# A decoder layer on one core: q/k/v projection by seven block products in place of eight, with other chains at the router and at the end

### Which function is being tuned?

```python
y = rmsnorm(h, norm_mix_g)
u, v_gm, qkv, z, a, bb = split(y @ w_in)            # q, k, v: 3 x 512 columns
out_a = gmlp_chunk_mixer(u, v_gm, ...)              # u * (W_s v + b), chunks of 128
q, k, v = split(silu(causal_dwconv(qkv, conv_w)))   # 4 taps
q, k = l2norm(q), l2norm(k)
out_b = rmsnorm(gated_delta_rule(q, k, v, g, beta)) * silu(z)
h = h + concat(out_a, out_b) @ w_out
# 32 experts, top 4 of a biased router, tokens sorted by expert, clamped SwiGLU
h = h + moe_ffn(rmsnorm(h, norm_ffn_g), router_w, router_b, ...)
return rmsnorm(h, final_norm_g)
```

### What was edited?

The q/k/v projection takes 256 columns at a time in six rounds. The contraction, the columns and the tokens are each cut in two, and the round is computed as seven products of half-size blocks (each four 512-column matmuls) from sums of blocks. GpSimd makes the sums of the weights, VectorE the sums of the activations (once) and of the products. The squares go from GpSimd to ScalarE, the gain of z is applied tile by tile.

In the mixers the first level of the inversion takes its starting matrix from the product on VectorE times a factor that GpSimd prepares, so that the transposes of `lower` go. The normalised rows go from two GpSimd passes to one pass of ScalarE; the gain `norm_ffn_g` is applied when an expert's rows are transposed. At the last pair the ranks, the transposes and the residual are put in another order, and the order of the experts is computed on 32 x 32 numbers and spread by one matmul. In the experts the norms of the first finished tiles move into the last expert's loop.

```diff
+            def weight_sums(u):
+                a11, a12, a21, a22 = w_part(u, 0, 0), w_part(u, 1, 0), w_part(u, 0, 1), w_part(u, 1, 1)
...
+                v.tensor_tensor(sA[0], a21, a22, ALU.add).then_inc(S("sum"), 1)
+                v.tensor_tensor(sA[1], sA[0], a11, ALU.subtract).then_inc(S("sum"), 1)
+                v.tensor_tensor(a21, a11, a21, ALU.subtract).then_inc(S("sum"), 1)
+                v.tensor_tensor(sA[2], a12, sA[1], ALU.subtract).then_inc(S("sum"), 1)
...
-            for c in range(KT):
-                pool.wait_ge(S("silu", c % 2), c // 2 + 1)
-                for hf in range(2):
-                    cell = qkvT[:, c, 512 * hf:512 * (hf + 1)]
-                    v.tensor_tensor(usq[:, 2 * c + hf, :], cell, cell, ALU.mult).then_inc(S("usq"), 1)
...
-            for c in range(12):
-                for hf in range(2):
-                    for k in range(KT):
-                        last = t_.matmul(bank(2 * s + hf), wq[w][:, k, s * P:(s + 1) * P],
-                                         yT[:, k, 512 * hf:512 * (hf + 1)], start=(k == 0), stop=(k == KT - 1))
...
+            def product(u, p, left, right):
+                to = bank((7 * u + p) % 6)
+                for k in range(KH):
+                    last = t_.matmul(to, left[:, k, :], right[:, k, :], start=(k == 0), stop=(k == KH - 1))
+                last.then_inc(S("prod"), 1)
...
+            for u in range(6):
+                product(u, 0, w_part(u, 0, 0), y_part(0, 0))
+                product(u, 1, w_part(u, 1, 0), y_part(1, 0))
+                if u == 0:
+                    gate(TT - 1)
...
+                    pe.wait_ge(S("t_sums"), 4)
+                product(u, 2, sA[1], tB[1])
+                if 1 <= u <= 4:
+                    square_sums(2 * u - 1)
+                product(u, 3, w_part(u, 0, 1), y_part(0, 1))
+                product(u, 4, sA[0], tB[0])
+                if 1 <= u <= 4:
+                    square_sums(2 * u - 2)
+                product(u, 5, w_part(u, 1, 1), tB[2])
+                product(u, 6, sA[2], y_part(1, 1))
...
+            for u in range(6):
+                combine(u, 1, first[:, lo], second[:, lo])
+                conv(2 * u, 0, 512)
+                combine(u, 2, first[:, hi], second[:, lo])
+                combine(u, 3, second[:, hi], first[:, hi])
+                combine(u, 4, first[:, hi], first[:, hi])
+                if 1 <= u <= 4:
+                    normalise(2 * u - 1)
+                combine(u, 5, second[:, lo], second[:, hi], ALU.subtract)
+                combine(u, 4, second[:, hi], second[:, hi])
+                conv(2 * u + 1, 0, SEQ)
+                combine(u, 6, first[:, hi], first[:, hi])
+                conv(2 * u, 512, 512)
+                if 1 <= u <= 4:
+                    normalise(2 * u - 2)
...
-                def lower(s):
-                    pe.wait_ge(S("LT", s), i + 1)
-                    for h in range(H):
-                        last = t_.transpose(bank(4 * s + 2)[:, h * P:(h + 1) * P], LT[s][:, h * P:(h + 1) * P], ident)
...
-            def h_norm(i, s):
-                rows = mixT[s].rearrange("p a b -> p (a b)")
-                v.tensor_scalar(rows, xh[s], small[:, 28 + s:29 + s], None, ALU.mult).then_inc(S("h2a", s), 1)
-                v.tensor_tensor(rows, rows, ffn_g[:], ALU.mult).then_inc(S("h2_ready", s), 1)
+            def h_norm(i, s):
+                act.wait_ge(S("h_rs", s), i + 1)
+                a.activation(mixT[s].rearrange("p a b -> p (a b)"), xh[s], ACT.Copy, scale=small[:, 28 + s:29 + s]
...
-            lists(last, 0)
-            h_norm(last, 1)
-            lists(last, 1)
+            for s in range(2):
+                lists(last, s)
...
-            project(i, 1, 1, range(4, KT))
+            project(i, 1, 1, range(0, 5))
             ranks(i, 0)
-            pe.wait_ge(S("h_ready", 1), i + 1)
+            project(i, 1, 1, range(5, KT))
             pe.wait_ge(S("hT_sb", 0), i + 1)
...
+            last_columns(1, (2, 3))
...
+            def tiles_between(m):
+                if m == 5:
+                    tile_mean(0, 0)
+                if m == 6:
+                    for t in range(2):
+                        tile_scale(t, 0)
```

More of the change, by code:

```diff
@@ L145, in program, with w_part, y_part @@
         cacc = [cut(1024, tmp0 + 2056 + 1024 * s) for s in range(2)]
-        usq = cut(8192, 0).rearrange("p (u c) -> p u c", u=2 * KT)
+        HALF, KH = SEQ // 2, KT // 2
+        tB = [r3(cut(2048, 2048 * n), KH) for n in range(3)]
+        usq = [r3(cut(1024, 6144 + 1024 * s), 2) for s in range(2)]
+        sA = [r3(cut(512, big0 + 1024 * 11), KH), r3(cut(512, big0 + 1024 * 11 + 512), KH), r3(cut(512, big0 + 1024 * 10 + 512), KH)]
+        def w_part(u, k, s):
+            return wq[u % 2][:, KH * k:KH * (k + 1), P * s:P * (s + 1)]
+        def y_part(k, half):
+            return yT[:, KH * k:KH * (k + 1), HALF * half:HALF * (half + 1)]
         used[0] = work0
@@ L261, in _ @@
                 sp.dma_start(wq[u], w_in_v[:, :, Q0 + 256 * u:Q0 + 256 * (u + 1)]).then_inc(S("wq_in", u), 16)
[L262 to L265, removed]
+            for u in range(2, 6):
+                sp.wait_ge(S("prod"), 7 * (u - 1))
+                sp.dma_start(wq[u % 2], w_in_v[:, :, Q0 + 256 * u:Q0 + 256 * (u + 1)]).then_inc(S("wq_in", u % 2), 16)
         @block.gpsimd
@@ L347, in norm_roots @@
             def norm_roots(c):
+                s, u = c % 2, c // 2
                 for hf in range(2):
-                    act.wait_ge(S("uss", c % 2), c - c % 2 + hf + 1)
-                    a.activation(usq[:, 2 * c + hf, :], bank(4 + 2 * (c % 2) + hf), ACT.Ln, bias=cst[:, C_EPS:C_EPS + 1]
-                                 ).then_inc(S("uss_log", c % 2), 1)
+                    act.wait_ge(S("uss", hf), 2 * u + 1 + (1 - s))
+                    a.activation(usq[s][:, hf, :], bank(6 + hf), ACT.Ln, bias=cst[:, C_EPS:C_EPS + 1]
+                                 ).then_inc(S("uss_log", hf), 1)
@@ new lines, in norm_roots, with silu_half, silu_second @@
+                    last = a.activation(usq[s][:, hf, :], usq[s][:, hf, :], ACT.Exp, scale=-0.5)
+                last.then_inc(S("urs", s), 1)
+            def silu_half(u, hf):
+                act.wait_ge(S("cacc", 0), 2 * u + hf + 1)
+                half = slice(512 * hf, 512 * (hf + 1))
+                a.activation(qkvT[:, 2 * u, half], cacc[0][:, half], ACT.Silu).then_inc(S("silu", 0), 1)
+            def silu_second(u):
+                act.wait_ge(S("cacc", 1), u + 1)
+                a.activation(qkvT[:, 2 * u + 1, :], cacc[1], ACT.Silu).then_inc(S("silu", 1), 1)
@@ new lines, in squares @@
+            def squares(c):
+                s, u = c % 2, c // 2
+                if u:
+                    act.wait_ge(S("unit", s), u)
+                act.drain()
+                a.activation(usq[s].rearrange("p a b -> p (a b)"), qkvT[:, c, :], ACT.Square).then_inc(S("usq", s), 1)
+            act.wait_ge(S("xn"), TT)
+            act.wait_ge(S("gate_done"), 8)
+            for u in range(6):
+                act.wait_ge(S("prod"), 7 * u + 1)
+                if u:
+                    act.wait_ge(S("cacc", 1), u)
+                a.activation(cb[1][:, CONV - 1:CONV - 1 + 512], bank(7 * u % 6), ACT.Copy).then_inc(S("p1_sb"), 1)
+                if u == 0:
+                    decay_exps()
+                else:
+                    silu_second(u - 1)
+                    if u <= 4:
+                        squares(2 * u - 1)
+                    silu_half(u - 1, 1)
+                    if u <= 4:
+                        squares(2 * u - 2)
+                silu_half(u, 0)
+                if 1 <= u <= 4:
+                    norm_roots(2 * u - 1)
+                    norm_roots(2 * u - 2)
+                if u == 5:
@@ L379, in _ @@
                     act.wait_ge(S("gc_ready"), 1)
+                    a.activation(sub_all[:], g_all[:], ACT.Exp)
                     a.activation(bx_all[:], gc_all[:], ACT.Exp).then_inc(S("ga_egc"), 1)
+            act.wait_ge(S("sum"), 24)
+            silu_second(5)
+            silu_half(5, 1)
         @block.tensor
@@ L409, in x_columns, with gate @@
                     last.then_inc(S("xT"), 1)
+            def gate(t):
+                pe.wait_ge(S("vn"), t + 1)
+                pe.wait_ge(S("gt_free"), t + 1)
+                for h in range(H):
+                    last = t_.matmul(bank(6)[:, h * P:(h + 1) * P], wsT[:, h, :], vn[:, h * P:(h + 1) * P],
+                                     start=True, stop=True)
+                last.then_inc(S("gate_ps"), 1)
             x_columns(0)
@@ L452, in _ @@
[L452 to L457, removed]
-                for hf in range(2):
-                    for k in range(KT):
-                        last = t_.matmul(bank(2 * s + hf), wq[w][:, k, s * P:(s + 1) * P],
-                                         yT[:, k, 512 * hf:512 * (hf + 1)], start=(k == 0), stop=(k == KT - 1))
[L462 to L470, removed]
```

(176 more changed lines are left out.)

165 lines of the change are left out of this document (81 added, 84 removed).

### Where does the old version spend its time?

How to read it: one execution, slowest core, us unless ns; L and a number is a source line. 1 busy time by engine, 2 the same in 40 slices (tenths; PEclk the granted TensorE clock), 3 DMA queues, 4 the chain that set the end, 5 groups by cost and what they waited for, 6 DMA issues and landing times.

```text
span 2389.2 us, 36378 instructions
## 1 busy us (share of the span) xinstructions
PE 2300.2 (96%) x14485; PEld 1929.9 (81%) x14486; DVE 710.5 (30%) x1644; ACT 367.0 (15%) x830; POOL 599.5 (25%) x802
## 2 busy tenths in 40 slices
PE   8999998999993999999999999999999999999996
PEld 4664446788772999999999999999887887878875
DVE  2123335455543116212222222222222221222223
ACT  2223543222220000011011111111000000000002
POOL 1112101234424211222223222223222222222222
PEclk9999999999996999999999999999999999999998
DMA  7000103011013966777778888889999999999995
GB/s 262 1 1 18 36 18 129 18 36 54 19 45 100 323 200 205 233 238 241 247 241 266 268 267 297 293 278 309 340 324 330 329 324 333 328 325 339 323 322 202
DMA packets 374914, 505.51 MB, mean 212 GB/s; under 512 B 12519, under 2 KB 288427, under 8 KB 374696
## 3 DMA queue, kind: packets, MB, share of 16 engines
q1 hardware_dynamic: 359848, 459.02, 57.5%
q0 software_dynamic: 14896, 44.14, 7.0%
HBM read 471.65 MB, written 34.13 MB: 212 GB/s over the span
## 4 chain that ended last, share of the span: by engine, by line
PE 65%; issue 1%; DVE 1%; DMA 1%; POOL 0%; DVEq 0%; POOLq 0%
PE ps L1501 42%; PE ps L1528 11%; PE ps L1513 9%; PE ps L1480 2%; PE ps L1489 1%; DMA arena<-h_dram,arena 0%; DVE arena L1720 0%; DMA arena<-list_dram 0%; POOL arena L1340 0%; POOL arena L1343 0%; POOL small L213 0%; POOL h_dram L1331 0%; DVE arena L1728 0%; DVE arena L1733 0%; DVE arena L1745 0%
## 5 line engine op out<-in xcount | busy, mean ns | idle before, releaser
L1501 PEld LDWEIGHTS ps<-arena 128*128 128x128 f32 x8192 | 1029.7, 191 | 8.9 <-issue 7.7
L1501 PE MATMUL ps<-arena 128*128 128x128 f32 (+15 forms) x8192 | 1035.7, 288 | 0.8 <-DVE arena L1642 0.8
L1666 DVE TENSOR_SCALAR arena<-ps,arena 128x128 f32<-128x128 f32 (+15 forms) x256 | 94.9, 371 | 1117.4 <-PE ps L1501 1117.0
L1340 POOL TENSOR_TENSOR arena<-arena 128x128 f32<-128x128 f32 (+15 forms) x256 | 132.6, 518 | 880.2 <-DVEq L1673 880.2
L1528 PE MATMUL ps<-arena 128*128 128x224 f32 (+14 forms) x1920 | 272.4, 303 | 0.0
L1412 ACT ACTIVATE arena<-arena 128x128 f32<-128x128 f32 (+15 forms) x256 | 83.6, 327 | 1219.1 <-DVE arena L1666 1219.1
L1528 PEld LDWEIGHTS ps<-arena 128*128 128x128 f32 x1920 | 270.1, 189 | 0.2
L1513 PE MATMUL ps<-arena 128*128 128x512 f32 x544 | 236.3, 592 | 0.0
L1513 PEld LDWEIGHTS ps<-arena 128*128 128x128 f32 x544 | 102.0, 190 | 122.0 <-issue 122.0
L435 PE MATMUL ps<-arena 128*128 128x384 f32 (+1 forms) x512 | 172.5, 496 | 3.3 <-DVEq L493 2.5
L460 PE MATMUL ps<-arena 128*128 128x512 f32 x384 | 166.6, 592 | 0.2 <-DVE ab L523 0.2
(11 more groups left out here) (242 smaller groups left out, 1555.7 us busy)
## 6 DMA issues: line engine op xcount, KB each, us to landing
arena<-in_exp_w_gu SPq DMA_DIRECT2D x256, 1024.0 KB, 7.8
arena<-in_exp_w_down SPq DMA_DIRECT2D x64, 2048.0 KB, 9.4
arena<-in_exp_b_down SPq DMA_DIRECT2D x17, 512.0 KB, 10.4
arena<-in_x SPq DMA_DIRECT2D x16, 512.0 KB, 9.2
arena<-in_w_in SPq DMA_DIRECT2D x8, 1024.0 KB, 7.1
h_dram<-arena SPq DMA_DIRECT2D x16, 512.0 KB, 2.8
arena<-in_w_out SPq DMA_DIRECT2D x1, 4096.0 KB, 14.3
arena<-h_dram SPq DMA_DIRECT2D x8, 512.0 KB, 8.0
```

The source lines that it names most:

```text
L1340: v.tensor_tensor(gmn[m % 2][:, 0:n], gmn[m % 2][:, 0:n], umn[m % 2][:, 0:n], ALU.mult).then_inc(S("gum", m % 2), 1)
L1501: last = t_.matmul(bank(m % 4)[:, q * CAP:q * CAP + n], wslot[g][:, k, 256 * q + c:256 * q + c + P], xT[:, k, 0:n], start=(k == 0), stop=( ...
L1666: v.tensor_scalar(gmn[r][:, 0:n], bank(m % 4)[:, 0:n], of[:, m:m + 1], LIMIT, ALU.add, ALU.min).then_inc(S("gmn", r), 1)
```

### How long did it take before?

| what | us |
|---|---|
| median of 3 runs | 2395.84 (2395.61 to 2397.44) |
| the profiled execution: its time | 2390.92 |
| its span | 2389.2 |
| PE busy in the span | 2300.2 (96%) |
| DVE, POOL, ACT busy | 710.5, 599.5, 367.0 |
| q/k/v stretch 192.00 to 378.20: PE, DVE, ACT, POOL busy | 185.95, 73.61, 81.69, 27.11 |
| mixers 384.60 to 758.10: PE, DVE, ACT, POOL busy | 335.39, 184.40, 92.73, 138.26 |
| experts 758.10 to 2368.90: PE busy | 1598.67 |
| end 2368.90 to 2389.20: PE, DVE busy | 0.00, 8.49 |

### Did it help?

Change in run time: -1.1%.

The changed kernel takes 2369.62 us (2367.14 to 2369.83, four runs), the kernel before 2396.12 us (2395.61 to 2397.44, four runs): a ratio of 0.9886, 95% interval 0.9869 to 0.9903. That is 26.5 us less. The table cuts both spans at the same events, read from the two timelines; the differences are rounded after subtracting.

What follows compares the result with a forecast made beforehand. TensorE was taken to bound the kernel where the projection changes, almost without waits. The terms -20.8 + 5 - 7 - 6 - 5 gave about -34 us: 2362 us, between 2353 and 2374.

Steps and rivals of the forecast that it cites:

- The products: q/k/v projection: one TensorE record in eight goes, -20.8 us; column sums and last differences cost 2, the projection's end about 3.
- GpSimd's sums of the weights: q/k/v projection: four GpSimd sums of about 1 us each per 256 columns, lying beside TensorE's work.
- The case in which TensorE would wait over 11 us a round: Six projection rounds: late bank adds eat the gain, time about 2430 us; slower had chance 0.02.
- that nothing happens ahead of the products: Token tiles before the q/k/v products: the sum held no term for this stretch.
- The mixers: Mixers: 32 transposes go (5.5 us), with parts of a 4.2 us wait and of 7.4 us at L844; together -7.
- The end of the router: Router's end: list writes no longer wait for two GpSimd passes, -4; next columns no longer behind ranks, -2.
- The planning of the experts' order: Router's end: the planning on VectorE was already hidden behind the list writes; no term in the sum.
- The end: Kernel's end: VectorE still scales tiles after TensorE stops; last half would run at about 2369.5 instead of 2374.95, -5 us.

### Why was the prediction right, and which steps missed?

The kernel became faster as forecast, and 2369.62 us lies between 2353 and 2374 us, but the forecast of 2362 us was 7.6 us too low. The main cause of the gain is that TensorE, which bounds the q/k/v projection, computes seven block products in place of eight: that stretch fell from 179.0 to 160.3 us, the largest single term. The second cause is the end of the router, 34.3 to 22.5 us. Putting the whole first block of the kernel before into the changed kernel gave 2378.65 us, and the changed block without its late start 2362.6 us: 16.05 us between them. As it stands, with the late start, the changed block is worth 9.0 of the 26.5 us (2378.65 - 2369.62); the other 17.5 come from behind it.

- **The products, forecast as -20.8 us, 2 us of them given back at the start of the stretch and 3 at the end: right.** It measured -18.7 and +2.8. VectorE is busy 109.3 of the 160.3 us, and TensorE waits 0.8 us: the sums free their banks in time. GpSimd's sums of the weights, forecast as about 1 us each, took 1.27 to 1.64 and stayed hidden. The case in which TensorE would wait over 11 us a round did not come; a gain of 34 us over six rounds would have been eaten at 5.7 us a round already.
- **The step that failed: that nothing happens ahead of the products.** The sum had no term for the token tiles. There GpSimd was given a wait for the gain of z ahead of its loop, for a load that lands at about 31 us. The second tile's root, which stands behind this wait in GpSimd's program, came at 31.32 us, TensorE stood 6.05 us for it, and the products began at 206.3 instead of 199.2 us. With this one wait moved to the first use of the gain the kernel took 2362.6 us, 7.0 less: nearly the whole distance to the forecast. The added work itself cost nothing there.
- **The mixers, forecast as -7 us: mis-sized, and one row of it read in the wrong place.** They gave 2.9. The forecast put together 5.5 us of transposes with parts of two waits, of 4.2 and 7.4 us. The 32 transposes in front of the first level of the inversion went. In the timeline of the kernel before, four transposes take about 0.44 us of TensorE in steady work (405.39 to 405.83), so the 32 are worth 8 x 0.44 = 3.5 us; the busy time of their group, 5.5 us, also counts the tails of each four and the low clock of the first ones. In the first pair the wait of 4.2 us did not go: VectorE is behind there, busy 4.85 of 5 us from 386 to 391 us, and TensorE waits at other instructions (1.8, 1.4 and 0.7 us up to 420 us). The wait of 7.4 us is not one of the mixers: 6.9 us of it lie behind the last product of the output projection, in the end of the router. The clock moves this stretch by as much as the change: the kernel before loses some 1.8 us where the granted clock is 0.91 from 580 to 600 us, (1 - 0.91) x 20, and the changed kernel nothing of the kind; in the first 55.4 us it is the other way, 0.94 before and 0.91 after, 1.7 us. So of the 2.9 us the change's own share is not told apart from the clock.
- **The end of the router, forecast as -6 us: the mechanism was right and the size half.** It gave 11.9. TensorE's wait for the choice of the experts, which the forecast had put to the mixers, fell here from 6.9 to 2.4 us, and one of 0.9 us came in its place. Two things were left out. The two passes in which GpSimd normalised the last tiles' rows do not only delay its list writes, they also hold up VectorE, which the choice of experts runs on; with these passes put back into the changed kernel the stretch was 32.3 us and the kernel took 2379.02 us. And with the wait ahead of it, TensorE's clock had fallen: in the kernel before the granted clock is 0.50 while the second logits run, the lower of its two levels, 1.2 GHz, after 3.5 us of idling and 1.2 more, and they take 3.62 us; after, 0.79 in that stretch, and 2.23 us. With the old order of ranks, transposes and residual put back, and the rows still normalised by ScalarE, the stretch was 28.4 us.
- **The planning of the experts' order, forecast as hidden: right.** With the long chain of VectorE put back the kernel took 2369.87 us.
- **The end, forecast as -5 us: mis-sized.** It gave 2.3. VectorE scales tiles earlier, but the stores of these tiles then begin before the last gather, and it lands 7.85 us after its issue instead of 4.3. Holding the stores back until the gather had landed brought it to 5.5 us, and the kernel took 2370.41 us, no less: the last scatter waits for all stores, which then end later. The remaining 1.2 us of the gather have no run that separates their cause.
- **The experts took 2.0 us more,** with the same products and no term in the sum. The granted clock shows where: in the 5 us that begin 4 us after the first transposes of the first expert it is 1.00 in the kernel before (773.41 to 778.41 us) and 0.58 in the changed one (750.24 to 755.24), (1.00 - 0.58) x 5 = 2.1 us. Six further kernels were traced, each the changed one with a part put back or moved: that with the old order at the last pair of chunks has the early rise too, 1.00 in that stretch, and 1611.1 us of experts; in the other five the clock is 0.50 to 0.54 there, and the experts take 1613.1 to 1613.7. What sets the time of the rise stays open.

In all, 7.1 us at the start, 4 in the mixers, 2.7 at the end and 2 in the experts came out worse than the sum had them, and the router's 6 us better; the near total is partly owed to errors of opposite sign, and 2362.6 us with the wait moved, so close to the forecast, is owed to them too.

### What carries over to other kernels?

A wait put ahead of an engine's loop delays what this engine does behind it, here GpSimd by 23.05 us and TensorE by 6.05: put it at the first use, and look at when the load lands. When TensorE bounds a stretch without waits, one record less is one record's time less (48 records, 20.3 us), as long as the sums fit on engines with room; the sum for such a change has to have a term for each stretch that its helpers touch, the earlier ones too. The waits in the row of a group can lie in more than one stretch: look where they lie before counting them to one. Work taken off GpSimd can be worth more than its own length: here some small operations of VectorE, 0.17 to 0.23 us long, ended only where a pass of GpSimd ended.

### What was not expected of the hardware?

TensorE's granted clock also fell while it was busy without a gap. In the kernel in which GpSimd's wait for the gain of z stands at its first use, the mixers show two such places; here is one, in windows of 2 us:

```profile
core 0: us, PE busy (x) PEld busy (x) DVE busy (x) ACT busy (x) POOL busy (x), PEclk, DMA share, GB/s
...
484.00:486.00 2.00, 2.00 (x21) 2.00 (x20) 0.69 (x1) 0.00 (x0) 0.00 (x0) 1.00 0.64 231
486.00:488.00 2.00, 2.00 (x16) 2.00 (x16) 0.00 (x0) 0.00 (x0) 0.00 (x0) 0.77 0.88 279
488.00:490.00 2.00, 2.00 (x11) 2.00 (x11) 0.08 (x1) 0.00 (x0) 0.00 (x0) 0.50 0.69 277
490.00:492.00 2.00, 2.00 (x18) 2.00 (x17) 1.00 (x2) 0.60 (x1) 0.00 (x0) 0.88 0.03 8
```

The clock goes from 1.00 to 0.50 and back within some 5 us, and 11 records run in 2 us instead of about 20. In windows of 20 us from 440 to 700 us such a place shows as 0.91. The trace of the changed kernel shows 1.00 in all of them, that of the kernel before one at 0.91, and the six kernels with a part put back or moved two each at 0.91, or once 0.86 and 0.97 side by side. The mixers of the changed kernel take 336.3 us, those of the six 338.2 to 340.1. By (1 - 0.91) x 20 a place costs 1.8 us, so two of them, 3.6 us, are about the whole difference. What sets them off is not shown. It is not DMA traffic alone: the share is up to 0.88 here, but 0.00 in the place of the kernel before (585 to 595 us). So differences of 3 us in this stretch between single executions are not read as an effect of a change.
